# A hybrid Mamba-2 and windowed-attention layer on eight cores: the normed input tile of the near steps made by GpSimd instead of ScalarE

### What does this kernel compute?

```python
# x (4, 8192, 1024) float32
def rms_norm(x, g):
    xf = x.astype(jnp.float32)
    y = xf * lax.rsqrt(jnp.mean(xf * xf, axis=-1, keepdims=True) + EPS)
    return (y * g.astype(jnp.float32)).astype(x.dtype)

h = rms_norm(x, norm_in_g)
proj = jnp.einsum('bsd,de->bse', h, w_in)          # 1024 -> 5152 columns
z, xbc, dt_raw, q, k, v, ga = jnp.split(proj, PROJ_SPLITS, axis=-1)
# A: xbc -> conv of 5 taps -> silu -> bidirectional SSD in chunks of 128, gated by silu(z), normed
# B: q, k, v -> attention in a window of 128 with sink and bias, gated by silu(ga), normed
out = rms_norm(x + concat(y_ssd, y_attn) @ w_out, final_norm_g)
```

### Which lines change?

In the near steps the multiplication of `xf` by `rsx` into `hbf` is taken out of ScalarE's slots 4 and 5, and GpSimd does it for both tiles in its slot 4, behind its work on the SSD state. The waits are the same as ScalarE's. Steps 0 to 14, which make the tiles of steps up to 16, keep ScalarE.

```diff
@@ ac_backward (ScalarE) @@
                 if t + 2 < NS:
                     if s in (0, 1):
                         ac_sumsq(t + 2, s)
-                    if s in (4, 5):
-                        ac_hbf(t + 2, s - 4)
@@ GpSimd @@
+    def po_hbf(t, u):
+        po.wait_ge(s_rs, t + 1)
+        po.wait_ge(s_hT[u], 16 * t)
+        po.tensor_scalar(hbf[u][:], xf[u][:], rsx[:, u:u + 1], None, ALU.mult, ALU.bypass).then_inc(s_hb, 1)
@@ po_backward @@
                 if s == 3 and t + 2 < NS:
                     po_rs(t + 2)
                 if own(c) and s == 4:
                     po_S(c, 0)
+                if s == 4 and t + 2 < NS:
+                    po_hbf(t + 2, 0)
+                    po_hbf(t + 2, 1)
                 if s == 7 and 1 <= t < NS:
                     po_halo(t)
```

### What does the profiler show before the change?

One profiled execution on the slowest core, in us unless ns is written; L12 is line 12 of the kernel. 1 busy time (PEld: TensorE's weight loads), 2 busy tenths in 40 slices (PEclk: granted clock), 3 DMA queues, 4 the chain that ended last, 5 costly groups with the idle time before them and its releaser, 6 DMA issues.

```text
span 1736.1 us, 53260 instructions; the slowest of 8 cores (1721.0 to 1736.1 us)
## 1 busy us (share of the span) xinstructions
PE 1497.8 (86%) x15728; PEld 1018.5 (59%) x15728; DVE 1225.2 (71%) x2959; ACT 1175.6 (68%) x2638; POOL 663.6 (38%) x839
## 2 busy tenths in 40 slices
PE   0688989899989898898898856699999999999995
PEld 0477767677777777777777733344444444444442
DVE  2467675457777777777777765588888888788873
ACT  4576667548888787878877774466666666666663
POOL 2001010012222222222222221467777777777774
PEclk9799999999999999999999976799999999999997
DMA  8799994337899899998977798767767676677663
GB/s 223 200 212 264 289 272 135 93 83 152 197 201 182 195 180 188 192 189 200 183 168 151 158 234 216 190 169 184 182 163 178 185 182 167 176 178 185 170 159 93
DMA packets 489204, 317.67 MB, mean 183 GB/s; under 512 B 417728, under 2 KB 424224, under 8 KB 488224
## 3 DMA queue, kind: packets, MB, share of 16 engines
q1 hardware_dynamic: 488928, 314.27, 77.0%
HBM read 140.12 MB, written 73.40 MB: 123 GB/s over the span
## 4 chain that ended last, share of the span: by engine, by line
PE 41%; issue 15%; ACT 12%; DVE 12%; DMA 9%; SPq 7%; POOL 2%; DVEq 1%; ACTq 0%; POOLq 0%
PE PJ L516 17%; PE PJ L1483 6%; PE QP L661 3%; SPq L410 3%; DVE Lt L1691 3%; DMA xf<-x 3%; DMA pT<-P 2%; ACT P L837 2%; PE PJ L1501 2%; PE QP L583 2%; DVE y L1729 2%; PE QP L1542 2%; SPq L480 2%; PE PX L683 2%; DMA stg<-w_in 1%
## 5 line engine op out<-in xcount | busy, mean ns | idle before, releaser
L516 PE MATMUL PJ<-hT,w_sb 128*128 128x256 bf16 x4128 | 497.2, 275 | 20.1 <-ACT xpad L804 8.8
L516 PEld LDWEIGHTS PJ<-hT,w_sb 128*128 128x128 bf16 x4128 | 401.0, 99 | 87.2 <-issue 28.7
L837 ACT ACTIVATE P<-LG,nm 128x384 bf16<-128x384 f32 (+1 forms) x512 | 308.1, 603 | 123.4 <-DVE nm L1086 108.8
L1086 DVE CUSTOM_DVE_ANT_0 LG<-QP,biasQ_sb,nsk 128x384 f32<-128x384 f32 (+1 forms) x512 | 291.0, 609 | 122.8 <-PE QP L661 118.1
L1501 PE MATMUL PJ<-wo,catT 128*128 128x512 bf16 x1024 | 245.7, 384 | 5.2 <-DMA catT<-catbf 5.2
L1483 PE MATMUL PJ<-wzg,hTc 128*128 128x512 bf16 x1024 | 246.5, 384 | 0.0
L1691 DVE SCALAR_TENSOR_TENSOR Lt<-QP,CBm 128x512 bf16<-128x512 f32 x256 | 176.0, 687 | 60.3 <-ACT QP L1602 54.8
L1501 PEld LDWEIGHTS PJ<-wo,catT 128*128 128x128 bf16 x1024 | 99.1, 98 | 119.4 <-issue 12.0
L1483 PEld LDWEIGHTS PJ<-wzg,hTc 128*128 128x128 bf16 x1024 | 98.4, 98 | 116.3 <-issue 12.0
L1602 ACT ACTIVATE QP<-QP 128x512 f32<-128x512 f32 x256 | 149.2, 584 | 19.8 <-PE QP L1542 13.1
L661 PE MATMUL QP<-KTz,QT 128*128 128x384 bf16 (+2 forms) x672 | 138.2, 295 | 19.7 <-DVE nm L1086 16.1
(11 more groups left out here) (158 smaller groups left out, 2997.2 us busy)
## 6 DMA issues: line engine op xcount, KB each, us to landing
xf<-x SPq DMA_DIRECT2D x64, 512.0 KB, 5.7
os<-ob SPq DMA_DIRECT2D x32, 512.0 KB, 5.4
oc<-os SPq DMA_DIRECT2D x32, 512.0 KB, 5.4
xr<-x SPq DMA_DIRECT2D x32, 512.0 KB, 4.6
out<-fin SPq DMA_DIRECT2D x32, 512.0 KB, 3.4
stg<-w_in SPq DMA_DIRECT2D x24, 512.0 KB, 7.1
xbcs<-xbcT SPq DMA_DIRECT2D x32, 384.0 KB, 3.0
xbc<-xbcs SPq DMA_DIRECT2D x32, 384.0 KB, 4.1
```

The costliest lines, as they stand in the source:

```text
L516: m = pe.matmul(out[:, c * 256:(c + 1) * 256].rearrange("p (a b) -> p a b", a=2), w_sb[:, kc, col + c * 128:col + (c + 1) * 128], hT[t % 3 ...
L837: ac.activation(P4[g % 3][:, (q % 2) * 2 + par, c0:384], LG[q % 4][:, par, c0:384], AF.Exp, scale=-1.0, bias=nm[m % 2][:, h:h + 1], accum_ ...
L1086: dv.tensor_tensor_reduce(out=LG[q % 4][:, par, c0:384], in0=QK[2 * (q % 2) + par][:, c0:384], in1=biasQ[:, h, c0:384], scale=-1.0, scalar ...
```

### How fast was the old version?

| | |
|---|---|
| time, three runs | 1730.97, 1814.42, 1876.84 us |
| the profiled execution's own time | 1737.2 us |
| its span, slowest core | 1736.1 us |
| spans of the eight cores | 1721.0 to 1736.1 us |
| TensorE busy | 86% of the span |
| VectorE busy | 71% |
| ScalarE busy | 68% |
| GpSimd busy | 38% |

### What did the forecast say?

TensorE, gapless while the tiles are made, and VectorE, pacing the logits, were taken as the bounds, not ScalarE. From a base of 1,731.0 us, minus 0 to 8 plus 0 to 4 us gave 1,729 us, range 1,712 to 1,746 us.

### Did it help?

The edit cost 1.8% of the run time.

| | before | after |
|---|---|---|
| ratio, after to before | | 1.0185, 95% interval 1.0170 to 1.0200 |
| lowest time | 1730.97 us | 1762.99 us |
| span of the profiled execution, slowest core | 1736.1 us | 1764.5 us |
| ScalarE busy | 1175.6 us | 1144.1 us |
| GpSimd busy | 663.6 us | 748.0 us |

The account below looks back on a forecast made before the run.

Parts of the forecast that it names:

- Of the 34 us taken from ScalarE, 26 to 34 us turn into idle time and 0 to 8 us into speed: Near steps 15 to 29: ScalarE sheds 34 us, mostly lost in longer waits for VectorE; exponentials feeding transposes sooner gain 0 to 8 us.
- GpSimd takes 1.0 to 1.9 us a tile: GpSimd's multiplication into bf16: 1.0 to 1.9 us a tile, from a 1.04 us conversion up to its scaling of the state.
- The tiles come 2 to 3.5 us later: GpSimd's two tiles, started behind the state scaling, end 2 to 3.5 us after ScalarE's; harmless, as read two steps later.
- The halo copies, the softmax sums and the transposes of `P` behind the tile in SyncE's queue slip by up to 3 us, at 0 to 4 us in all: Work queued behind GpSimd's tiles and in SyncE's queue slips up to 3 us, costing 0 to 4 us in all.
- The other side: VectorE slowed by GpSimd, or a late halo, 1,770 us: VectorE slows at shared memory or late halo holds convolutions: 2.5 us a step, 1,770 us; chance of over 2% slower 0.04.

### Why was the prediction wrong?

**Main cause.** The kernel became 1.85% slower because GpSimd had the second normed tile ready 5.3 us later in a step than ScalarE had. SyncE issues its transfers in program order, and its queue stood still in front of the tiles' transposes, with the transposes of the attention's exponentials `P` behind them: the first of these started 3.5 us later. The tiles themselves were in no hurry. Three runs show it. With the tiles' transposes and the next loads of x issued four slots later, and GpSimd still making the tiles, the ratio to the kernel before was 0.9982. The same move made in the kernel before gave about 0.995 from two executions, so some 0.5% of it is the move's own. With ScalarE still making the tiles, only two slots later, the ratio was 1.0119. With GpSimd's tile work cut from 2.85 to 1.89 us a tile it was 1.0065.

The table has medians of 11 steps on the slowest core, in us after the inverse root `rsx`. The fourth column is the landing of the second transpose of `P` behind the tiles, and in the two kernels with the transfers moved, of the same transpose, which there goes ahead of the tiles' transposes and the loads of x.

| kernel | second tile ready | transpose of `P` starts | next one landed | ratio |
|---|---|---|---|---|
| before, transfers moved | 6.8 | 9.5 | 18.2 | about 0.995 |
| changed kernel, transfers moved | 12.1 | 9.6 | 20.2 | 0.9982 |
| before | 6.8 | 10.2 | 23.7 | 1 |
| GpSimd, tensor operand, 1.89 us a tile | 10.2 | 12.0 | 24.7 | 1.0065 |
| ScalarE, two slots later | 11.0 | 12.6 | 25.7 | 1.0119 |
| changed kernel | 12.1 | 13.7 | 26.1 | 1.0185 |
| changed kernel, sum `sn` made first | 12.3 | 13.8 | 26.6 | 1.0187 |

The loss follows the transposes of `P` in all rows, and not the tile: the second row has the tile as late as the changed kernel. From the start of the transpose of `P` the loss is 0.36, 0.50 and 0.53% for each microsecond of delay (0.65% for 1.8 us, 1.19% for 2.4 us, 1.85% for 3.5 us).

Where the delay comes out can be read in one step. TensorE multiplies the values by the transposed `P`, and it has to wait for the second transpose behind the tiles. In the kernel before, that transpose starts at 646.25 us and lands 10.0 us later, at 656.25 us:

```profile
646.25 4.40 SPq L480 DMA_TRANSPOSE pT<-P  x1
656.39 0.51 PE L683 MATMUL PX<-Vr,pT 128*128 128x64 bf16 x12 [1.59 <-DMA pT<-P]
```

and in the kernel after it starts at 667.24 us and lands 9.1 us later, at 676.4 us:

```profile
667.24 4.54 SPq L480 DMA_TRANSPOSE pT<-P  x1
676.51 0.51 PE L683 MATMUL PX<-Vr,pT 128*128 128x64 bf16 x12 [2.49 <-DMA pT<-P]
```

From 460 to 900 us TensorE waited like this 2 times before, 2.5 us in all, and 9 times after, 14.6 us in all. ScalarE's waits for a buffer of `P` to be transposed and free grew from 5.8 to 15.9 us. The chain of work that ended last runs through the tiles, SyncE's queue and a transpose of `P` in this step of the kernel after (start, length; the tiles, the second tile's transpose, a transpose of `P`, the loads of x, two more transposes of `P`, ScalarE's exponential):

```profile
655.95 5.66 POOL hbf L1256 x2
661.78 1.22 SPq L410
663.15 1.51 SPq L480
664.76 0.86 SPq L401
...
667.24 4.54 SPq L480
671.93 5.82 DMA pT<-P
...
678.01 0.15 ACT P L837
```

The Trainium skill, DMA: Bandwidth & Descriptors, Anatomy of one DMA — SWDGE (gpsimd) path, says that a semaphore wait of a DMA happens on the issuing sequencer before dispatch. The trace agrees, here for DMAs that SyncE issues: its sequencer showed 2.5 us with nothing issued while it waited for the first tile.

Point by point:

- *Of the 34 us taken from ScalarE, 26 to 34 us turn into idle time and 0 to 8 us into speed.* Right in kind. ScalarE's busy time fell by 31.5 us, and none of it shows as speed: even with the transfers moved, the 11 steps took 461.1 us with ScalarE relieved and 460.6 us with ScalarE making the tiles. It made room for a new wait of 4.9 us a step for a late softmax sum: with that wait still there and only the transfers moved, the kernel ran at 0.9982; with the wait taken away alone, at 1.0187.
- *GpSimd takes 1.0 to 1.9 us a tile.* This term was mis-sized, and it was the first step that failed. It measured 2.85 us. The lower bound was a plain conversion and the upper one a product of two tensors of the same size, taken as the dearer form; the product with a per-partition scalar proved to be dearer than both. With the tensor form the same tile took 1.89 us, the predicted upper bound, and the ratio was 1.0065. The Trainium skill, GPSIMD Engine Reference, Engine selection, puts two-input work at about twice VectorE's time and one-input work near line rate; here the one-tensor product took 2.85 us and the two-tensor one 1.89 us, so the measurement decides.
- *The tiles come 2 to 3.5 us later.* It was 5.3 us for the second one (12.1 against 6.8 us after `rsx`), for the same reason.
- *The halo copies, the softmax sums and the transposes of `P` behind the tile in SyncE's queue slip by up to 3 us, at 0 to 4 us in all.* This is the step that carries the miss. The path was named and its slip nearly right, 3.5 us at the first transpose of `P`, but the price was wrong by a factor of six or more: the slip was priced as if it came once and were absorbed. It comes back in each of the steps with attention. The 11 steps became 24.6 us longer on the slowest core (31.4 us at their end less 6.7 us at their start) and 27.4 us on average over the cores. The kernel before had shown that there was little slack to absorb it: its exponentials already waited 5.8 us for these transposes between 560 and 880 us. Even the tile time of 1.89 us, within the predicted bounds, cost 0.65%, some 11 us.
- *The other side: VectorE slowed by GpSimd, or a late halo, 1,770 us.* The time was near (1,763 us the lowest), the mechanism wasn't that. VectorE's maximum took 613 ns on average before and after between 560 and 880 us. The halo copies came 13.0 us after `rsx` in place of 8.5 us, but they did so too with the transfers moved, where the loss was gone, and with ScalarE's tiles two slots later they were on time and the kernel still lost 1.19%.

Steps without attention lose nothing. In steps 15 to 17, where GpSimd makes the tiles too but no attention runs in slots 4 to 7, the time from `rsx` to `rsx` over three steps was 96.0 us in both kernels.

One loss of another kind showed beside it: with ScalarE keeping the tiles on time and GpSimd given 8 small multiplications a step that nobody reads, 7.4 us in all, the kernel was 1.42% slower, with a wait of 7.3 us a step for the late sum. So both queues behind GpSimd's work can have a price. In the changed kernel the one through ScalarE, 4.9 us of wait against 2.3 us of tile work given up, is not seen: with the transfers moved, the 11 steps took 461.1 us with GpSimd's tiles and 460.6 us with ScalarE's. What stays open is which of GpSimd's late pieces costs the 1.42%, and how the hold splits between the tiles' transposes and the loads of x, which were always moved together.

### What carries over to other kernels?

When work moves to another engine, list what stands behind it in two programs: on the engine that takes it, and in every in-order queue that waits for its result. A result that is read two steps later can still be urgent if a DMA issuer waits for it with urgent transfers behind; issue such a transfer where its input has long been made. A delay of a queue comes back in each step, so multiply it by the steps before calling it small.

### What did the runs show of the hardware?

- On GpSimd a multiplication of a 128 by 1024 float32 tile into bf16 took 2846 ns with a per-partition scalar operand and 1893 ns with the same scalar given as a broadcast tensor operand; a plain conversion took 1036 ns, and ScalarE's multiplication 1137 ns.
- A transpose of `P` that SyncE issued right behind the loads of x was slow: in the steps shown it took 4.4 and 4.5 us to issue and 10.0 and 9.1 us to land. In the same step with the loads moved away it took 1.5 us to issue and 3.8 us to land.
- Longer gaps of TensorE some 25 us behind `rsx` went with a lower granted clock after them. Between 460 and 900 us the mean granted clock of the slowest core was 0.97 before, 0.94 after, and 0.98 with the transfers moved. In the changed kernel TensorE was busy 0.65 of 3 us, and then the clock fell; the stretches (length; PE, PEld, DVE, ACT, POOL busy; granted clock; DMA) are:

```profile
670.00:673.00 3.00, 2.56 (x33) 1.85 (x31) 2.96 (x10) 1.56 (x5) 0.20 (x1) 1.00 1.70 350
673.00:676.00 3.00, 0.65 (x2) 0.19 (x2) 2.84 (x14) 0.23 (x1) 0.00 (x0) 1.00 0.88 116
676.00:679.00 3.00, 2.48 (x50) 2.00 (x54) 2.22 (x7) 2.20 (x7) 0.00 (x0) 0.74 1.29 228
679.00:682.00 3.00, 2.11 (x44) 1.56 (x36) 0.00 (x0) 2.98 (x11) 1.83 (x6) 0.69 0.95 74
```

A mean between 0.5 and 1 is a mix of the two levels, 1.2 and 2.4 GHz. The convolution's matmuls into PX, which run there, took 357 ns on average in place of 323 ns (560 to 880 us). That part of the 2.3 us a step follows from the gaps and wasn't tried apart from them.
